# Turning the keys of heads 1 to 5 with VectorE and SBUF-to-SBUF transfers in a hybrid decoder block on eight cores

## The chip, the cores and the metric

One Trainium2 chip, all eight cores. Each core runs the same program on its own window of the input: core c computes 128 of the 1024 output tokens and everything before them that these need. The time of a run is the device time of the slowest core, in microseconds (us). Inside a core TensorE multiplies matrices, VectorE and ScalarE do elementwise work, GpSimd a few powers, and SyncE issues nearly all DMA transfers. The engines run their own instruction streams in order and meet at semaphores.

## The reference

One pre-norm layer: a single input projection feeds three groups of heads, whose gated outputs are joined and go through one output projection. The part that matters here is the gated delta rule of six heads (`gdn`), 128 tokens by 128 channels a chunk:

```python
ck = l2_normalize(ck.reshape(bsz, seq, GDN_HEADS, HEAD_DIM))
a_mat = jnp.where(strict, jnp.einsum('bhcid,bhcjd->bhcij', k_beta, k) * decay, 0.0)
u = lax.linalg.triangular_solve(t_mat, v * beta[..., None], ...)
w = lax.linalg.triangular_solve(t_mat, k_beta * jnp.exp(gc)[..., None], ...)
def step(s, inp):
    v_new = u_c - jnp.einsum('bhld,bhde->bhle', w_c, s)
    s = s * gl_c[..., None, None] + jnp.einsum('bhld,bhle->bhde', k_c, v_new)
```

`k_c` is wanted in two layouts: channels on partitions for products with the state, tokens on partitions for the update of the state and for the norm of each key.

## The kernel before, in words

The sequence is cut into 8 chunks of 128 tokens (`NC`). TensorE runs one long list of projections in "units" (`project`, lines 1596 and 1602, three fp32r products per term), and the steps of the heads are threaded through it: `plan` gives each step of a head a number of projection ticks that go ahead of it (`fill`). So the order on TensorE is written out ahead, and a step that is not ready stops the projections behind it too.

A head h (`gdn(h)`) first inverts its triangular blocks (`inverted`, the levels b4 to t6), then runs the recurrence: for each chunk c three TensorE products, `ks` (L2016, key times state), `y` (L2022, inverse times rhs) and `up` (L2035, transposed key times zed), with a VectorE operation behind each: rhs (L1534), zed (L1537), state (L1546, for c = 0 a copy, L1544). Chunk 7 has no state of its own. Between these VectorE prepares head h+1 (`next_steps`): at c = 0 the last tap of the value convolution (`conv_tap`, L1131), at c = 1 the mLSTM norm of the head before, at c = 2 `m_start`, at c = 3 `key_squares` (L1224, which waits for all eight `g_sq` of ScalarE), at c = 4 `scales`, from c = 5 on `pairs`. It also takes quarters of the weight split (`w_lo`, L1058), each of which waits for ScalarE's `w_hi` (L743).

In the same recurrence TensorE makes the decays of head h+1 after c = 0 (`decays`, L1732), turns its keys after c = 2 (`keys`, L1743: eight 128x128 transposes into PSUM), and multiplies keys by keys after c = 4 (`key_pairs`, L1753). ScalarE copies the turned keys out (L842, two 128x512 copies into `fks`, which is the tile `even` or `odd`) and takes a Square with a sum for each of the 8 chunks (L846); behind these in its queue stand the copies that free the projection banks (L781, L782), the value gate (L830) and the next `w_hi`. TensorE's `project` waits until the unit two before the next one is copied out.

SyncE waits in order too: in `loads(units)` for the projection units whose weights may be overwritten, in `cut_out` for the cut blocks of the next head.

Of the kernel before, what the change touches and what calls it, by code (L numbers as in the profile page):

```python
# [19 lines left out]
ACT = mybir.ActivationFunctionType  # L20
# [3 lines left out]
P = 128  # L24
# [28 lines left out]
DECAYS, TURN, PRODUCTS = 0, 2, 4  # L53
# [4 lines left out]
LEAD = 8  # L58
# [181 lines left out]
def build(nc, x, live, away, mem, norm_g, w_in, conv_w, a_log, dt_bias, gdn_g, i_bias, f_bias, mlstm_g,  # L240
          mem_g, w_kv, w_out, final_g, out, cut, inverse):
    ctx = ExitStack()
    with ctx:
# [114 lines left out]
        def early(name, shape, dt=F32):  # L358
# [53 lines left out]
            unit_done unit_out  # L412
            g_tab g_gu g_decay g_exp g_exu g_tap g_conv g_silu g_kt g_fk g_sq g_sse g_rk g_w g_kk g_pair g_vt g_nv
            q_conv q_silu q_turned q_sq q_pair q_sse q_rq
            g_zero g_cut g_cut_out g_blocks g_binv g_binv_out g_back g_mt0 g_a g_x g_b g_m g_c g_mt g_ks g_r g_y g_z g_up g_s g_qs g_cq g_att g_o g_osq g_oms g_ors g_done
            m_fed m_state m_gu m_exp m_sig m_turned m_kq m_pair m_pm m_num m_car m_hs m_hsq m_ms m_rs m_out
            x_qt x_qc x_sc x_nb x_p x_pt x_pc x_o x_out
            z_silu x_silu mixed t_turned t_hi t_lo o_y o_sq o_ms o_rs o_out o_gain o_last o_st o_loaded
# [72 lines left out]
        def _(sp):  # L491
# [95 lines left out]
            for h in range(GH):  # L587
                cum = plan(h)
                loads(cum["d1"][1] if h else last_unit(4))
                sp.wait_ge(S["g_binv"], h + 1)  # L590
                sp.dma_start(inverse, b_inv[:, :, :]).then_inc(S["g_binv_out"], 16)
                if h == 0:
                    loads(last_unit(5))
                sp.wait_ge(S["g_binv_out"], 16 * (h + 1))
                sp.dma_start(by_rows[:, :, :], by_tokens(inverse)).then_inc(S["g_back"], 16)
                if h == 0:
                    sp.wait_ge(S["g_back"], 16)
                loads(cum["s6"][1])
                if h + 1 < GH:
                    cut_out(h + 1)  # L600
# [106 lines left out]
        def _(act):  # L707
# [129 lines left out]

            def keys(h):

                for half in range(2):  # L840
                    act.wait_ge(S["g_kt"], 2 * h + half + 1)
                    act.activation(fks[h % 2][:, 4 * half:4 * half + 4, :],  # L842
                                   ps[:, key_bank(h) + half, :].rearrange("p (c t) -> p c t", c=4), ACT.Copy).then_inc(S["g_fk"], 1)
                for c in range(NC):
                    act.wait_ge(S["g_fk"], 2 * h + c // 4 + 1)
                    act.activation(raw[:, 0, LEAD + c * P:LEAD + (c + 1) * P], fks[h % 2][:, c, :], ACT.Square,  # L846
                                   accum_out=sm[:, 0, c:c + 1]).then_inc(S["g_sq"], 1)


# [186 lines left out]
        def _(dve):  # L1036
# [405 lines left out]
            def last_steps(c):  # L1442
# [11 lines left out]
                if c == 7:  # L1454
                    m_norm(MH - 1)

            def next_steps(h, c):

                if c == 0:
                    conv_tap(h + 1, 1, 3)  # L1460
                if c == 1 and h:
                    m_norm(h - 1)
                if c == 2:
                    m_start(h)
                if c == 3:
# [126 lines left out]
        def _(pe):  # L1592
# [144 lines left out]
            def keys(h):  # L1737

                pe.wait_ge(S["g_silu"], 2 * h + 1)
                pe.wait_ge(S["g_exp"], 2 * h + 2)  # L1740
                for half in range(2):
                    for c in range(4 * half, 4 * half + 4):
                        mm = pe.transpose(ps[:, key_bank(h) + half, (c % 4) * P:(c % 4 + 1) * P], kcs[h % 2][:, c, :],  # L1743
                                          ident[:, :])
                    mm.then_inc(S["g_kt"], 1)

            def key_pairs(h):

                kc = kcs[h % 2]
                for half in range(2):  # L1750
                    pe.wait_ge(S["g_fk"], 2 * h + half + 1)
                    for c in range(4 * half, 4 * half + 4):
                        mm = pe.matmul(ps[:, 4 + half, (c % 4) * P:(c % 4 + 1) * P], kc[:, c, :], kc[:, c, :],  # L1753
                                       start=(c % 4 == 0), stop=(c % 4 == 3), skip_group_check=True)
                    mm.then_inc(S["g_kk"], 1)
# [160 lines left out]
            def gdn(h):  # L1916
# [95 lines left out]
                for c in range(NC):  # L2012
                    fill(h, f"r{c}", cum)
                    if c:
                        pe.wait_ge(S["g_s"], 7 * h + c)
                        pe.matmul(ps[:, 2, 0:P], kc[:, c, :], state[:, :], start=True, stop=True).then_inc(S["g_ks"], 1)  # L2016
                    fill(h, f"y{c}", cum)
                    if c == 0:
                        pe.wait_ge(S["g_mt"], ABOVE * (h + 1))
                    else:  # L2020
                        pe.wait_ge(S["g_r"], 7 * h + c)
                    pe.matmul(ps[:, 3, 0:P], minv_t[:, c, :], vc[:, 0, :] if c == 0 else rhs[:, c % 2, :],  # L2022
                              start=True, stop=True).then_inc(S["g_y"], 1)
                    if c == OWN:
                        if h + 1 < GH:
                            pe.wait_ge(S["g_pair"], 2 * h + 3)
                        else:
                            pe.wait_ge(S["m_hs"], MH)
                        pe.matmul(ps[:, 4, 0:P], qt[:, h % 2, :], state[:, :], start=True, stop=True).then_inc(S["g_qs"], 1)
                    fill(h, f"s{c}", cum)  # L2030
                    pe.wait_ge(S["g_z"], NC * h + c + 1)
                    if c == 0:
                        pe.wait_ge(S["q_pair"], h + 1)
                    if c < OWN:
                        pe.matmul(ps[:, 6, 0:P], fks[h % 2][:, c, :], zed[:, c % 2, :], start=True, stop=True).then_inc(S["g_up"], 1)  # L2035
# [49 lines left out]
```

## Time and profile before

| | us |
|---|---|
| median of 3 runs | 588.96 |
| lowest | 588.85 |
| highest | 647.8 |
| the profiled execution | 585.12 |
| its span, slowest core | 583.1 |
| spans of the 8 cores | 576.4 to 583.1 |

| engine, slowest core | busy us | share of the span |
|---|---|---|
| TensorE products | 546.7 | 94% |
| TensorE weight loads | 493.7 | 85% |
| VectorE | 390.5 | 67% |
| ScalarE | 310.0 | 53% |
| GpSimd | 45.6 | 8% |

The span runs from the first to the last instruction of a core; 2.0 us of the profiled execution lie outside it. The profile marks about 40 us at the end of each core for the output stage, and five recurrences that prepare a next head before that, near 164, 238, 311, 387 and 462 us. Matmul ends are modelled, so starts are the times to read.

### The profile page before, as it was taken

What the parts mean: (1) busy time and instruction counts of PE and PEld (TensorE: products, weight loads), DVE (VectorE), ACT (ScalarE), POOL (GpSimd) and SP (SyncE); (2) the same over time, 40 slices, a digit from 0 to 9 for tenths busy, and PEclk for the clock granted to TensorE, in tenths of its full rate; (3) what the DMA queues carried; (4) which work ended last, traced back from release to release, by engine and by line L of the source; (5) the groups of instructions that cost most, each with busy time, mean ns of one, the idle gap of its engine ahead of it and who ended that gap; (6) DMA issues with size and microseconds to landing.
All of it is one profiled execution on the core that took longest, in us unless ns stands there. A gap on an engine that the chain in (4) does not pass through costs nothing.

```text
span 583.1 us, 11983 instructions; the slowest of 8 cores (576.4 to 583.1 us)
## 1 busy us (share of the span) xinstructions
PE 546.7 (94%) x4883; PEld 493.7 (85%) x4883; DVE 390.5 (67%) x987; ACT 310.0 (53%) x646; POOL 45.6 (8%) x76
## 2 busy tenths in 40 slices
PE   6799989999999999999999999999999999998974
PEld 3567789888999888998899988899888998997864
DVE  3876498727536798447974678655789647766784
ACT  4767564327546166561755716368164763456332
POOL 4411100000001001010010100011000110000001
PEclk9998999999999999999999999999999999998998
DMA  7852054730701525200250053400434302414620
GB/s 187 233 168 74 0 154 145 201 98 2 217 1 30 146 60 147 74 1 13 79 146 2 3 153 81 141 6 2 145 87 125 100 1 72 136 31 146 216 73 36
DMA packets 75576, 54.40 MB, mean 93 GB/s; under 512 B 16561, under 2 KB 73728, under 8 KB 75522
## 3 DMA queue, kind: packets, MB, share of 16 engines
q1 hardware_dynamic: 75378, 53.38, 32.4%
q8 instruction: 38, 0.62, 0.4%
q10 hardware_dynamic: 144, 0.26, 0.1%
q14 instruction: 16, 0.13, 0.1%
HBM read 52.32 MB, written 1.31 MB: 92 GB/s over the span
## 4 chain that ended last, share of the span: by engine, by line
PE 71%; DVE 15%; DMA 5%; ACT 5%; issue 3%; SPq 0%; POOL 0%; POOLq 0%; DVEq 0%; ACTq 0%
PE ps L1602 27%; PE ps L1596 24%; DVE w_lo L1058 6%; PE ps L2022 3%; ACT w_hi L743 2%; PE ps L1753 2%; PE ps L1617 2%; DMA w_raw<-in_w_in 2%; DMA x_in<-in_x 2%; PE ps L2035 1%; PE ps L2001 1%; PE ps L2008 1%; DVE block_step L1358 1%; DVE ex L1242 1%; PE ps L1901 1%
## 5 line engine op out<-in xcount | busy, mean ns | idle before, releaser
L1602 PE MATMUL ps<-w_hi,xn_hi 128*128 128x256 f32 x512 | 152.0, 297 | 0.1
L1602 PE MATMUL ps<-w_lo,xn_hi 128*128 128x256 f32 x512 | 147.9, 289 | 0.0
L1602 PE MATMUL ps<-w_hi,xn_lo 128*128 128x256 f32 x512 | 147.7, 288 | 0.0
L1058 DVE TENSOR_TENSOR w_lo<-w_raw,w_hi 128x512 fp32r<-128x512 f32 x172 | 111.5, 683 | 10.3 <-ACT w_hi L743 9.8
L1602 PEld LDWEIGHTS ps<-w_hi,xn_hi 128*128 128x128 f32 x512 | 97.4, 190 | 1.4 <-DVE w_lo L1058 0.8
L1602 PEld LDWEIGHTS ps<-w_lo,xn_hi 128*128 128x128 f32 x512 | 97.5, 190 | 0.3
L1602 PEld LDWEIGHTS ps<-w_hi,xn_lo 128*128 128x128 f32 x512 | 97.3, 190 | 0.6
L1596 PE MATMUL ps<-xn_hi,w_hi 128*128 128x512 f32 (+1 forms) x240 | 90.4, 377 | 1.4 <-DVE w_lo L1058 1.4
L1596 PE MATMUL ps<-xn_lo,w_hi 128*128 128x512 f32 (+1 forms) x240 | 89.7, 374 | 0.0
L1596 PE MATMUL ps<-xn_hi,w_lo 128*128 128x512 f32 (+1 forms) x240 | 89.7, 374 | 0.0
L743 ACT ACTIVATE w_hi<-w_raw 128x2048 fp32r<-128x2048 f32 (+1 forms) x44 | 82.3, 1876 | 7.2 <-DMA w_raw<-in_w_out 5.3
L1596 PEld LDWEIGHTS ps<-xn_hi,w_hi 128*128 128x128 f32 x240 | 45.4, 189 | 9.6 <-DVE w_lo L1058 2.5
L1596 PEld LDWEIGHTS ps<-xn_hi,w_lo 128*128 128x128 f32 x240 | 45.5, 190 | 7.5
L1596 PEld LDWEIGHTS ps<-xn_lo,w_hi 128*128 128x128 f32 x240 | 45.4, 189 | 6.9
L1537 DVE TENSOR_SCALAR zed<-ps,sm 128x128 f32<-128x128 f32 x48 | 16.8, 351 | 48.2 <-PE ps L2022 48.2
L766 ACT ACTIVATE raw<-ps 128x512 f32<-128x512 f32 x24 | 14.3, 597 | 54.4 <-PE ps L1596 54.4
L781 ACT ACTIVATE kend<-ps,wend 128x128 f32<-128x128 f32 x42 | 15.2, 363 | 49.8 <-PE ps L1602 49.8
L1131 DVE SCALAR_TENSOR_TENSOR kc<-raw,params,kc 128x1024 f32<-128x1024 f32 x18 | 23.1, 1283 | 7.6 <-ACT kc L825 7.2
L2022 PE MATMUL ps<-rhs,minv_t 128*128 128x128 f32 x84 | 18.2, 298 | 8.8 <-DVE rhs L1534 8.5
L1358 DVE SCALAR_TENSOR_TENSOR block_step<-b_pairs,b_inv 64x15 f32<-64x15 f32 (+7 forms) x90 | 17.8, 198 | 11.0 <-DMA b_pairs<-cut 8.1
L1546 DVE SCALAR_TENSOR_TENSOR state<-state,tab,ps 128x128 f32<-128x128 f32 x36 | 12.5, 348 | 18.1 <-PE ps L2035 17.9
L775 ACT ACTIVATE own<-ps 128x256 f32<-128x256 f32 x16 | 6.1, 384 | 34.8 <-PE ps L1602 34.8
(330 smaller groups left out, 1041.5 us busy)
## 6 DMA issues: line engine op xcount, KB each, us to landing
w_raw<-in_w_in SPq DMA_DIRECT2D x19, 1024.0 KB, 6.3
w_raw<-in_w_in SPq DMA_DIRECT2D x24, 512.0 KB, 5.4
x_in<-in_x SPq DMA_DIRECT2D x8, 512.0 KB, 9.3
w_raw<-in_w_mem_kv SPq DMA_DIRECT2D x4, 1024.0 KB, 7.8
w_raw<-in_w_out SPq DMA_DIRECT2D x8, 512.0 KB, 4.5
w_raw<-in_w_out SPq DMA_DIRECT2D x4, 640.0 KB, 4.8
x_in<-in_mem SPq DMA_DIRECT2D x2, 512.0 KB, 5.4
w_raw<-in_w_out SPq DMA_DIRECT2D x4, 256.0 KB, 4.9
```

The costliest lines, as they stand in the source:

```text
L743: act.activation(w_hi[:, s % RING, :, cols], w_raw[:, s % RING, :, cols], ACT.Copy).then_inc(w_hi_done, 1)
L766: act.activation(raw[:, b, LEAD + half * HALF:LEAD + (half + 1) * HALF], ps[:, bank, :], ACT.Copy)\
L781: act.activation(kend[:, part % 2, :], ps[:, bank, 0:P], ACT.Copy, scale=wend[:, n, part:part + 1])
L1058: ins = dve.tensor_tensor(low, w_raw[at], w_hi[at].bitcast(F32), ALU.subtract)
L1131: ins = dve.scalar_tensor_tensor(out=dst, in0=raw[:, b, FIRST + tap:FIRST + tap + SEQ], scalar=params[:, col:col + 1], in1=dst, op0=ALU.mu ...
L1358: chain.done(dve.scalar_tensor_tensor(out=step, in0=column, scalar=-1.0, in1=row, op0=ALU.mult, op1=ALU.mult))
L1537: dve.tensor_scalar(zed[:, c % 2, :], ps[:, 3, 0:P], sm[:, late_row(h) if c < OWN else weight_row(h), c:c + 1], None, ALU.mult)\
L1546: ins = dve.scalar_tensor_tensor(out=state[:, :], in0=state[:, :], scalar=tab[:, h, T_L, c:c + 1], in1=ps[:, 6, 0:P], op0=ALU.mult, op1=AL ...
L1596: return pe.matmul(dst, (wh, wh, wl)[term][:, k, :], (xh, xl, xh)[term][:, k, :], start=(j == 0), stop=(j == UNIT - 1))
L1602: return pe.matmul(dst, (xh, xh, xl)[term][:, k, :], (wh, wl, wh)[term][:, k, :], start=(j == 0), stop=(j == UNIT - 1))
L1617: pe.matmul(ps[:, 7, 0:P + 1], kend[:, part % 2, :], vx[:, part % 2, :], start=(part == 0), stop=(part == OWN - 1)).then_inc(S["m_fed"], 1)
L2022: pe.matmul(ps[:, 3, 0:P], minv_t[:, c, :], vc[:, 0, :] if c == 0 else rhs[:, c % 2, :], start=True, stop=True).then_inc(S["g_y"], 1)
```

## The change

For heads 1 to 5 the turn moves from TensorE and ScalarE to VectorE and the DMA queue. VectorE transposes the keys in 32x32 blocks in four instructions, two each at c = 0 and c = 1 (`turn_keys`), into `raw[:, 0]`, with the 256 columns ordered so that token d of chunk c stands at 8 d + c. SyncE then moves the sixteen 32-row blocks to their places in `fks` (`keys_moved`, rows of 1 KB). The last tap of the value convolution goes from c = 0 to c = 2. ScalarE's squares wait for all sixteen transfers (`g_k_moved`, 256 for a head). The squares and the `up` products read the keys of heads 1 to 5 with a step of 8 elements (32 bytes). `key_pairs` no longer waits for ScalarE's copy. Head 0 stays as it was.

```diff
+        turned_k = raw[:, 0, LEAD:]
+        def keys_of(h, c):
+            return fks[0][:, c, :] if h == 0 else flat(fks[h % 2]).rearrange("p (d c) -> p c d", c=NC)[:, c, :]
...
+            def keys_moved(h):
+                sp.wait_ge(S["g_k_turned"], h)
+                turned, moved = turned_k.rearrange("p (b x) -> p b x", b=4), flat(fks[h % 2])
+                for a in range(4):
+                    for b in range(4):
+                        sp.dma_start(moved[32 * b:32 * b + 32, a * 256:(a + 1) * 256], turned[32 * a:32 * a + 32, b, :])\
+                            .then_inc(S["g_k_moved"], 16)
...
+                if h + 1 < GH:
+                    loads(cum["s0"][1])
+                    keys_moved(h + 1)
                 loads(cum["s6"][1])
...
+                if h:
+                    act.wait_ge(S["g_k_moved"], 256 * h)
+                for half in range(2 if h == 0 else 0):
+                    act.wait_ge(S["g_kt"], half + 1)
...
-                    act.activation(raw[:, 0, LEAD + c * P:LEAD + (c + 1) * P], fks[h % 2][:, c, :], ACT.Square,
+                    act.activation(raw[:, 0, LEAD + c * P:LEAD + (c + 1) * P], keys_of(h, c), ACT.Square,
...
+            def turn_keys(h, half):
+                dve.wait_ge(S["g_decay"], 2 * h + 2)
+                dve.wait_ge(S["g_silu"], 2 * h + 1)
+                for b in (2 * half, 2 * half + 1):
+                    ins = dve.transpose(turned_k[:, 256 * b:256 * (b + 1)].rearrange("p (j c) -> p c j", c=NC),
+                                        kcs[h % 2][:, :, 32 * b:32 * b + 32])
+                if half == 1:
+                    ins.then_inc(S["g_k_turned"], 1)
...
-                if c == 0:
+                if c < 2:
+                    turn_keys(h + 1, c)
+                if c == 2:
                     conv_tap(h + 1, 1, 3)
...
-                    pe.wait_ge(S["g_fk"], 2 * h + half + 1)
+                    if h == 0:
+                        pe.wait_ge(S["g_fk"], half + 1)
...
-                        pe.matmul(ps[:, 6, 0:P], fks[h % 2][:, c, :], zed[:, c % 2, :], start=True, stop=True).then_inc(S["g_up"], 1)
+                        pe.matmul(ps[:, 6, 0:P], keys_of(h, c), zed[:, c % 2, :], start=True, stop=True).then_inc(S["g_up"], 1)
...
-                    if c == TURN and h + 1 < GH:
-                        keys(h + 1)
```

On VectorE, in the recurrence of head 1, from the state of chunk 0 to that of chunk 2, before:

```order
L1544 COPY state<-ps 128x128
L1131 SCALAR_TENSOR_TENSOR vc_103<-raw,params,vc_103 128x1024
L1534 SCALAR_TENSOR_TENSOR rhs<-ps,tab,vc_110 128x128
L1537 TENSOR_SCALAR zed<-ps,sm 128x128
L1546 SCALAR_TENSOR_TENSOR state<-state,tab,ps 128x128
L1295 TENSOR_TENSOR sm<-sm 128x1
L1297 SCALAR_TENSOR_TENSOR own<-mhs,sm,own 128x128
L1534 SCALAR_TENSOR_TENSOR rhs<-ps,tab,vc_110 128x128
L1537 TENSOR_SCALAR zed<-ps,sm 128x128
L1546 SCALAR_TENSOR_TENSOR state<-state,tab,ps 128x128
L1267 TENSOR_SCALAR mdm<-upper,tab 128x128
```

The same place in the changed kernel (line numbers are its own):

```order
L1577 COPY state<-ps 128x128
L1483 STREAM_TRANSPOSE raw<-kc_102 128x8x32 x2
L1567 SCALAR_TENSOR_TENSOR rhs<-ps,tab,vc_110 128x128
L1570 TENSOR_SCALAR zed<-ps,sm 128x128
L1579 SCALAR_TENSOR_TENSOR state<-state,tab,ps 128x128
L1483 STREAM_TRANSPOSE raw<-kc_102 128x8x32 x2
L1316 TENSOR_TENSOR sm<-sm 128x1
L1318 SCALAR_TENSOR_TENSOR own<-mhs,sm,own 128x128
L1567 SCALAR_TENSOR_TENSOR rhs<-ps,tab,vc_110 128x128
L1570 TENSOR_SCALAR zed<-ps,sm 128x128
L1579 SCALAR_TENSOR_TENSOR state<-state,tab,ps 128x128
L1152 SCALAR_TENSOR_TENSOR vc_103<-raw,params,vc_103 128x1024
```

The transposes take the tap's place at c = 0 and come in ahead of the norm at c = 1; the tap now stands behind the state of c = 2.

On ScalarE, in the same recurrence, from the exponentials of the decays to the value gate, before, with the semaphores it waits for:

```order
L835 ACTIVATE ex<-ps 128x512 [waits g_decay] x2
L781 ACTIVATE kend<-ps,wend 128x128 [waits m_fed,unit_done]
L782 ACTIVATE vx<-ps 128x128
L781 ACTIVATE kend<-ps,wend 128x128 [waits m_fed,unit_done]
L782 ACTIVATE vx<-ps 128x128
L842 ACTIVATE even<-ps 128x512 [waits g_kt] x2
L846 ACTIVATE raw,sm<-even 128x128 [waits g_fk] x8
L781 ACTIVATE kend<-ps,wend 128x128 [waits m_fed,unit_done]
```

In the changed kernel:

```order
L853 ACTIVATE ex<-ps 128x512 [waits g_decay] x2
L799 ACTIVATE kend<-ps,wend 128x128 [waits m_fed,unit_done]
L800 ACTIVATE vx<-ps 128x128
L799 ACTIVATE kend<-ps,wend 128x128 [waits m_fed,unit_done]
L800 ACTIVATE vx<-ps 128x128
L867 ACTIVATE raw,sm<-even 128x128 [waits g_k_moved]
L867 ACTIVATE raw,sm<-even 128x128 x7
L799 ACTIVATE kend<-ps,wend 128x128 [waits m_fed,unit_done]
```

The two copies are gone, and the first square waits for the transfers in their place; what stood behind the squares stands behind them still.

On SyncE, between the last weight load ahead of this recurrence and the cut of the next head, the changed kernel has:

```order
L510 DMA w_raw<-in_w_in 128x8x128 [waits unit_done]
L510 DMA w_raw<-in_w_in 128x8x128
L581 DMA even<-raw 32x256 [waits g_k_turned]
L581 DMA even<-raw 32x256 x15
L594 DMA cut<-by_rows 128x8x16 [waits g_cut]
```

The sixteen transfers are new there, and the queue waits for VectorE's transposes ahead of them.

## Rows read from the trace of the kernel before

**Rows 1.** The page: busy time of the engines, and the chain that ended last.
```profile
PE 546.7 (94%) x4883; PEld 493.7 (85%) x4883; DVE 390.5 (67%) x987; ACT 310.0 (53%) x646; POOL 45.6 (8%) x76
PE 71%; DVE 15%; DMA 5%; ACT 5%; issue 3%; SPq 0%; POOL 0%; POOLq 0%; DVEq 0%; ACTq 0%
```

**Rows 2.** Windows: length, busy us (instructions) by engine, clock, DMA share, GB/s.
```profile
238.00:272.00 34.00, 33.33 (x271) 32.41 (x270) 17.36 (x48) 14.38 (x44) 1.65 (x1) 1.00 0.00 1
```

**Rows 3.** Timeline of TensorE, recurrence of head 1: start, duration, engine, line, operation.
```profile
246.66 1.04 PE L1743 MATMUL ps<-ident,kc 128*128 128x128 f32 x8
...
253.04 0.39 PE L2022 MATMUL ps<-rhs,minv_t 128*128 128x128 f32 x2
```

**Rows 4.** Timeline of VectorE, recurrence of head 1, with idle time and its releaser.
```profile
243.35 0.35 DVE L1546 SCALAR_TENSOR_TENSOR state<-state,tab,ps 128x128 f32<-128x128 f32 x1 [0.83 <-PE ps L2035]
...
244.41 0.35 DVE L1534 SCALAR_TENSOR_TENSOR rhs<-ps,tab,vc 128x128 f32<-128x128 f32 x1 [0.26 <-PE ps L2016]
...
251.50 0.16 DVE L1224 TENSOR_SCALAR sm<-sm 128x8 f32<-128x8 f32 x1
...
252.41 0.35 DVE L1534 SCALAR_TENSOR_TENSOR rhs<-ps,tab,vc 128x128 f32<-128x128 f32 x1 [0.55 <-PE ps L2016]
```

**Rows 5.** Line 1387 by itself (ns min/median/max); lines and shapes, two of 1024 elements.
```profile
L1387 DVE STREAM_TRANSPOSE odd<-odd x3: 446/446/447, 116.9 to 443.0; 128x256 f32<-128x256 f32 x3
...
L1256 DVE TENSOR_REDUCE by_rows<-raw 128x128 f32<-128x1024 f32 x5 | 9.7, 1934 | 0.2
...
L1254 DVE TENSOR_TENSOR raw<-ex,block_mask 128x1024 f32<-128x1024 f32 x5 | 6.1, 1218 | 0.0
```

**Rows 6.** Timeline of SyncE's queue: start of an issue, its duration, line.
```profile
20.62 0.35 SPq L548 DMA_DIRECT2D gcol<-in_mlstm_i_bias  x1
21.02 0.38 SPq L548 DMA_DIRECT2D gcol<-in_mlstm_f_bias  x1
...
23.74 0.25 SPq L557 DMA_DIRECT2D param_rows<-in_gdn_norm_g  x1
...
151.39 0.99 SPq L504 DMA_DIRECT2D w_raw<-in_w_in  x2
```

**Rows 7.** Line 591 by itself, 64 KB out of SBUF: from issue to landing.
```profile
DMA to landing us min/median/max: 1.9/1.9/1.9
```

**Rows 8.** Timeline of ScalarE, head 1: first copy, first and last square.
```profile
247.29 1.09 ACT L842 ACTIVATE even<-ps 128x512 f32<-128x512 f32 x2 [1.51 <-PE ps L1743]
248.26 0.31 ACT L846 ACTIVATE raw<-even 128x128 f32<-128x128 f32 x1
...
250.32 0.30 ACT L846 ACTIVATE raw<-even 128x128 f32<-128x128 f32 x1
```

**Rows 9.** Timeline of VectorE, recurrence of head 3: state of c = 1, key squares.
```profile
393.10 0.35 DVE L1546 SCALAR_TENSOR_TENSOR state<-state,tab,ps 128x128 f32<-128x128 f32 x1 [1.04 <-PE ps L2035]
...
402.22 0.16 DVE L1224 TENSOR_SCALAR sm<-sm 128x8 f32<-128x8 f32 x1
```

**Rows 10.** Timelines of VectorE and ScalarE, recurrence of head 4.
```profile
467.78 0.35 DVE L1546 SCALAR_TENSOR_TENSOR state<-state,tab,ps 128x128 f32<-128x128 f32 x1 [0.83 <-PE ps L2035]
...
478.00 0.34 DVE L1534 SCALAR_TENSOR_TENSOR rhs<-ps,tab,vc 128x128 f32<-128x128 f32 x1
...
475.44 1.91 ACT L743 ACTIVATE w_hi<-w_raw 128x2048 fp32r<-128x2048 f32 x1
```

**Rows 11.** Lines and shapes: weight loads of the product with the turned key.
```profile
L2035 PEld LDWEIGHTS ps<-zed,even 128*128 128x128 f32 x42 | 6.5, 189 | 0.0
```

**Rows 12.** Clock in a stretch (windows), and TensorE's timeline before and in it.
```profile
48.00:54.00 6.00, 6.00 (x27) 5.13 (x27) 3.91 (x12) 3.91 (x11) 1.66 (x1) 0.72 0.30 104
...
42.44 1.03 PE L1673 MATMUL ps<-ident,x_tok 128*128 128x128 f32 x8
...
46.73 1.96 PE L1714 MATMUL ps<-pick,gz 48*128 48x24 f32 x16 [0.48 <-ACT gz L752]
...
49.90 1.91 PE L1673 MATMUL ps<-ident,x_tok 128*128 128x128 f32 x8
```

More of the change, by code:

```diff
@@ L414, in build @@
             q_conv q_silu q_turned q_sq q_pair q_sse q_rq
-            g_zero g_cut g_cut_out g_blocks g_binv g_binv_out g_back g_mt0 g_a g_x g_b g_m g_c g_mt g_ks g_r g_y g_z g_up g_s g_qs g_cq g_att g_o g_osq g_oms g_ors g_done
+            g_zero g_cut g_cut_out g_blocks g_binv g_binv_out g_back g_mt0 g_a g_x g_b g_m g_c g_mt g_ks g_r g_y g_z g_up g_s g_k_turned g_k_moved g_qs g_cq g_att g_o g_osq g_oms g_ors g_done
             m_fed m_state m_gu m_exp m_sig m_turned m_kq m_pair m_pm m_num m_car m_hs m_hsq m_ms m_rs m_out
@@ L838, in keys @@
             def keys(h):
[L840 to L843, printed above, removed]
+                if h:
+                    act.wait_ge(S["g_k_moved"], 256 * h)
+                for half in range(2 if h == 0 else 0):
+                    act.wait_ge(S["g_kt"], half + 1)
+                    act.activation(fks[0][:, 4 * half:4 * half + 4, :],
+                                   ps[:, key_bank(0) + half, :].rearrange("p (c t) -> p c t", c=4), ACT.Copy).then_inc(S["g_fk"], 1)
                 for c in range(NC):
-                    act.wait_ge(S["g_fk"], 2 * h + c // 4 + 1)
-                    act.activation(raw[:, 0, LEAD + c * P:LEAD + (c + 1) * P], fks[h % 2][:, c, :], ACT.Square,
+                    if h == 0:
+                        act.wait_ge(S["g_fk"], c // 4 + 1)
+                    act.activation(raw[:, 0, LEAD + c * P:LEAD + (c + 1) * P], keys_of(h, c), ACT.Square,
                                    accum_out=sm[:, 0, c:c + 1]).then_inc(S["g_sq"], 1)
@@ L1749, in key_pairs @@
                 kc = kcs[h % 2]
+                if h:
+                    pe.wait_ge(S["g_silu"], 2 * h + 1)
+                    pe.wait_ge(S["g_exp"], 2 * h + 2)
                 for half in range(2):
-                    pe.wait_ge(S["g_fk"], 2 * h + half + 1)
+                    if h == 0:
+                        pe.wait_ge(S["g_fk"], half + 1)
                     for c in range(4 * half, 4 * half + 4):
```

## The prediction

> **What bounds the kernel now.** I read the page first: TensorE has a product running in 546.7 of 583.1 us, and 71% of the chain that ended last is TensorE's [rows 1]. A window over the recurrence of head 1 says the same of the stretch that the change touches: 33.33 of 34 us busy, clock at its full 2.4 GHz, and the DMA engines at rest [rows 2]. So whatever TensorE no longer issues is worth its length, and any wait of TensorE is lost. VectorE (17.36 us) and ScalarE (14.38 us) have room, but their products are needed at set places: the list of TensorE is written out, and it stops at `y` of a chunk until that chunk's rhs is there. The timelines are the views that decide here, not the sums.
>
> **What is removed.** Eight transposes a head, 1.04 us from 246.66 [rows 3], so 5.2 us in five heads. That is all TensorE can get back. ScalarE loses two copies, 1.09 us a head [rows 8]; it is off the path, so this is worth nothing by itself.
>
> **What is added, in order of time.** Everything below is for the recurrence of head 1, which prepares head 2.
>
> VectorE: a transpose of 256 columns took 446 ns [rows 5], two in a row about 0.82. At c = 0 they stand where a longer tap stood and wait for the decays, which TensorE issues right then; the rhs of c = 1 has its time. At c = 1 two more come behind the state. That state ended at 243.70 (243.35 + 0.35) [rows 4]; I call this time S. The turned keys are there at S + 0.9, with 0.1 for the semaphore. The rhs of c = 2 stood at 244.41 [rows 4] and now comes about 0.6 later; TensorE has a fill ahead of that `y`, and I take 0.2 a head for this and for the tap that now lies behind the state of c = 2.
>
> SyncE: sixteen issues. Its small issues stand 0.40 us apart (20.62, 21.02), the shortest is 0.25 long (23.74), and a pair of weight loads took 0.99 for two [rows 6]. The new ones are small, of 32 rows; I take 0.41 and keep 0.27 and 0.50 as ends. The last begins at S + 0.9 + 15 x 0.41 = S + 7.05. The nearest landing, 64 KB out of SBUF, took 1.9 us [rows 7]: S + 8.95. No load was in flight here (DMA share 0.00 [rows 2]), so the moving itself adds little: the whole head is 512 KB. No other transfer is held back by the new wait, since the loads behind it need later units.
>
> ScalarE: the eight squares took 2.36 us (248.26 to 250.32 + 0.30) [rows 8]. They end at S + 8.95 + 0.1 + 2.36 = S + 11.4.
>
> VectorE again: `key_squares` at c = 3 waits for all eight. Before, it ran at 251.50 [rows 4], S + 7.8. So it is **3.6 us late**, and VectorE takes its instructions in order: behind it stand the second half of this step (the whole step took 0.28), the rhs of c = 4 (0.35), and so TensorE's `y` of c = 4. With 0.1 for a semaphore the product can start 0.75 after key_squares is released, 255.1 + 0.75 = 255.85. It stood at 253.04 [rows 3]: **2.8 us lost**. The 1.04 us saved after c = 2 are in this already: TensorE only comes to the stop sooner and waits 3.8 us.
>
> Other heads: in head 3 the same distance was 402.22 - 393.45 = 8.8 instead of 7.8 [rows 9], which makes key_squares 2.6 late; there is a weight quarter between it and the rhs, so nearly all of it, 2.5, is lost. Heads 0 and 2 have distances between these two; I take 2.9 each. In head 4 the order on ScalarE adds a second delay: the `w_hi` of 475.44 (1.91 us) stands behind the squares, and a quarter of it must be split (0.6) before the rhs of 478.00 [rows 10]. S is 468.13, the squares end at 479.5, a unit's copies take 0.6, `w_hi` 1.9 and the quarter 0.6: the rhs at 482.6, **4.6 late**.
>
> Sum: 2.8 + 2.9 + 2.9 + 2.5 + 4.6 = 15.7, and 1.0 for c = 1 and c = 2, is 16.7 us.
>
> **Reads with a step.** Keys now lie 32 bytes apart for writing (transpose), for ScalarE's squares and for TensorE's weight loads. The trace has one such read: the reduce of 1024 elements that steps over 64 bytes takes 1934 ns, a product over as many in a row 1218 [rows 5], 0.7 ns an element more. For 128 elements of a square that is 0.09 us, eight in a row 0.7 a head; for the last two transposes 0.36. All of it lies on the chain above: 0 to 5.4 us in five heads, and I take 2.7. A weight load of the `up` product took 189 ns, overlapped [rows 11]; seven products a head use two passes each, so 70 loads. At 0.09 more each that is 6.3 us, at nothing 0; I take 1.3, as loads hide behind products in part.
> The Trainium skill (SBUF — State Buffer, "Door 1: The DMA port swizzle") says that SBUF has 16-byte lines and that each access that crosses to a new line pays; by it all three kinds pay, and the sum would stand at the upper ends. The reduce agrees in kind; of ScalarE and TensorE no row shows it.
>
> **The clock.** After 0.48 us of idle time and 1.96 us of sixteen small products from 46.73 the granted clock fell, and a turn of eight that took 1.03 us took 1.91 [rows 12]. Over 48 to 54 us its mean was 0.72, so 0.28 x 6 = 1.7 us were lost (the low level is 1.2 GHz). Each of the new waits is longer than that idle time, and no row shows what one of 3.8 us does alone. I charge 1.7 in four of five heads, 6.8; ends 0 and 8.5.
>
> **The sum.** 16.7 + 2.7 + 1.3 + 6.8 = 27.5. The profiled execution of 585.12 would become 612.6. The median of the runs is 588.96, 3.8 above that execution, and by it the time is 616.5. Between the two I say **615 us**, 4.4% over the median.
>
> **Rivals.**
> 1. *The transfers land in time, and only the saving is left* (not slower). This needs key_squares' 7.8 to hold 0.9 + 15 p + 1.9 + 2.5, with 0.8 us of slack before `y`: p = 0.22 us an issue or less, under the shortest row (0.25 and the gap behind it). Then 5.2 us come back, and c = 1 and c = 2 cost about 1: 585. Against it: every issue of SyncE. Chance 5%, with "faster by over 2%" 1%.
> 2. *The issues are fast, no penalty for the step, no fall of the clock.* At p = 0.27 each head is 15 x 0.14 = 2.1 us better: 16.7 - 10.5 = 6.2, or 595. For it: the 0.25 row, which moves one row only. With half of the other costs it ends near 600. 17%.
> 3. *The forecast.* 60%.
> 4. *The issues or the step cost more.* At p = 0.50 15 x 0.09 x 5 = 6.8 us more, and the reads with a step at their upper ends 7.7 more: 629. For it: 0.99 for two large ones, and the reduce. 18%.
> The Trainium skill (DMA: Bandwidth & Descriptors, "Rules for kernel authors") tells to put many small transfers together, as under 64 KB mostly overhead is paid. These carry 32 KB each. By that rule sixteen transfers cost by their number, as in cases 3 and 4, against rival 1; here rows of 64 KB that took 1.9 us agree that the bytes hardly count.
>
> **Range and chances.** 598 to 630: it leaves out rival 1, the half of rival 2 in which no other cost is added, and a corner of case 4. A difference of 2% is about what a measurement of this kernel can tell from none; that is 600.7 us. Cases 3 and 4 lie above it (78%), rivals 1 and 2 below (21% within 2%), faster 1%.
>
> **What would show each step.** No L1743 work after head 0, and the `up` of c = 2 followed by projections at once. Sixteen issues on SyncE, about 0.41 apart, beginning 0.9 after the state of c = 1, the last landing about 9 us after that state. ScalarE idle before its first square, released by a DMA. VectorE idle 3 to 4 us before key_squares, released by a square; TensorE idle as long before the `y` of c = 4, longer in head 4. Squares of 0.31 us or longer, weight loads of 189 ns or longer. A clock of 0.5 for some us behind each stop. The prediction falls if the issues stand 0.2 us apart, or if key_squares finds its sums ready.

## The result, and the profile after

The changed kernel takes **644.84 us** (median of 4 runs, 642.09 to 646.62), and its time stands to that of the kernel before as **1.0946** (95% interval 1.0875 to 1.1017). I had said 615 us, 598 to 630: the direction was right, the size was not. In some executions, whatever the kernel, the cores of one die run at a lower granted clock and the time is longer; medians here are of all executions, and the ratios leave these out. The profiled execution took 642.09 us, with a span of 640.3 us on its slowest core, against 583.1 [rows 1].

The page of the changed kernel, busy times and the chain that ended last:

```profile
PE 564.9 (88%) x4843; PEld 510.3 (80%) x4843; DVE 401.0 (63%) x1007; ACT 309.9 (48%) x636; POOL 43.8 (7%) x76
...
PEclk9988999999969999889999699997999987999998
...
PE 66%; DVE 11%; SPq 8%; ACT 6%; DMA 4%; issue 4%; POOL 0%; POOLq 0%; DVEq 0%; ACTq 0%
```

TensorE has 40 instructions fewer and is busy 18 us longer. SyncE's queue, 0% of the chain before [rows 1], is 8% of it now, and the line of the clock dips once a head.

The waits (engine, what it waited for: us in sum, times, longest). Here and below, "before" and "after" are the kernel before and the changed one. Before:

```profile
PE ps L2022 <- DVE rhs L1534: 8.5, 13, 1.6
```

After:

```profile
PE ps L2059 <- DVE rhs L1567: 47.1, 18, 9.4
DVE sm L1245 <- ACT raw L867: 42.9, 6, 8.2
```

The stop that I forecast is there. In the recurrence of head 1 the timelines of VectorE, SyncE, ScalarE and TensorE show its whole course (start, duration, engine, line, operation, idle time and its releaser):

```profile
254.74 0.35 DVE L1579 SCALAR_TENSOR_TENSOR state<-state,tab,ps 128x128 f32<-128x128 f32 x1 [1.07 <-PE ps L2072]
255.00 1.17 DVE L1483 STREAM_TRANSPOSE raw<-kc 128x256 f32<-128x256 f32 x2
...
256.20 10.42 SPq L581 DMA_DIRECT2D even<-raw  x16
...
267.92 0.43 ACT L867 ACTIVATE raw<-even 128x128 f32<-128x128 f32 x1 [10.76 <-DMA even<-raw]
268.35 0.41 ACT L867 ACTIVATE raw<-even 128x128 f32<-128x128 f32 x1
...
271.36 0.17 DVE L1245 TENSOR_SCALAR sm<-sm 128x8 f32<-128x8 f32 x1 [8.18 <-ACT raw L867]
...
272.04 0.80 PE L2059 MATMUL ps<-rhs,minv_t 128*128 128x128 f32 x2 [7.24 <-DVE rhs L1567]
```

S, the end of the state of chunk 1, is 254.74 + 0.35 = 255.09. The sixteen issues begin at S + 1.1 and take 10.42 us, 0.65 each. The first square starts at S + 12.8, and `key_squares` runs at S + 16.3, where it ran at S + 7.8 before [rows 4]. It is 8.5 us late, not 3.6.

**Where the 57 us are.** VectorE's rhs comes once a chunk, so the distances between its starts divide the kernel into steps. Head 1 before: 248.78, 252.41, 257.70 for chunks 3, 4 and 5, so 3.63 and 5.29 us. Summed in this way over heads 0 to 4, on the slowest core of each kernel:

| from rhs to rhs, us | before | after | difference |
|---|---|---|---|
| chunk 1 to 2 | 17.8 | 21.7 | +3.9 |
| 2 to 3 | 22.4 | 21.6 | -0.8 |
| **3 to 4 (the stop)** | 20.9 | 58.5 | **+37.6** |
| **4 to 5 (behind it)** | 26.0 | 38.3 | **+12.3** |
| 5 to 6, and 6 to 7 | 42.4 | 44.4 | +2.0 |
| between the heads | 249.1 | 248.9 | -0.2 |
| head 5, chunk 1 to 7 | 22.7 | 24.3 | +1.6 |
| sum | 401.2 | 457.7 | +56.4 |

These are the slowest cores. On all eight the stop takes 57.4 to 59.2 us after and 20.9 before; between the heads the cores take 246.4 to 249.0 before and 248.6 to 251.7 after, so on the average core some 2 us lie there too, and what makes them is not shown.

Head 5 prepares no next head: its 1.6 us over six steps are the reads with a step, 0.27 us a step; where the keys lie in a row (e2, below) head 5 takes 22.8 us. The step from chunk 4 to 5 has no new wait of that length. The windows of head 1 say what it has (length, busy us by engine, granted clock, DMA share, GB/s). Before, chunk 3 to 4 and 4 to 5:

```profile
248.78:252.41 3.63, 3.63 (x33) 3.63 (x32) 1.32 (x6) 3.61 (x17) 0.67 (x1) 1.00 0.00 0
252.41:257.70 5.29, 5.29 (x48) 5.29 (x47) 2.23 (x9) 3.80 (x7) 0.98 (x1) 1.00 0.00 0
```

After:

```profile
260.38:271.64 11.26, 4.33 (x33) 3.91 (x31) 1.32 (x6) 3.72 (x18) 0.03 (x1) 0.82 0.12 32
271.64:279.50 7.86, 7.46 (x41) 7.46 (x42) 2.22 (x10) 5.06 (x8) 1.62 (x1) 0.61 0.00 0
```

TensorE is busy in 7.46 of the second 7.86 us with fewer products than before, at a mean clock of 0.61: most of the step runs at the low level of 1.2 GHz. The sixteen products of `key_pairs` show it singly:

```profile
275.23 3.18 PE L1790 MATMUL ps<-kc 128*128 128x128 f32 x16
```

In a kernel whose clock held (e7, below) they took 1.95.

### The profile page after: what moved, and what is told of

Read it like the earlier page. It is cut to its first block, busy times and chain, and to the rows that moved or that the text cites. A ratio compares the mean times of both kernels' runs of the same rounds, so it can differ in the third digit from the quotient of the medians.

```text
span 640.3 us, 12003 instructions; the slowest of 8 cores (633.4 to 640.3 us)
## 1 busy us (share of the span) xinstructions
PE 564.9 (88%) x4843; PEld 510.3 (80%) x4843; DVE 401.0 (63%) x1007; ACT 309.9 (48%) x636; POOL 43.8 (7%) x76
## 4 chain that ended last, share of the span: by engine, by line
PE 66%; DVE 11%; SPq 8%; ACT 6%; DMA 4%; issue 4%; POOL 0%; POOLq 0%; DVEq 0%; ACTq 0%
PE ps L1629 25%; PE ps L1635 21%; SPq L581 7%; DVE w_lo L1079 5%; PE ps L2072 2%; PE ps L1790 2%; PE ps L2059 2%; ACT raw L867 2%; DMA w_raw<-in_w_in 2%; ACT w_hi L761 1%; PE ps L1650 1%; PE ps L1938 1%; PE ps L2045 1%; DMA x_in<-in_x 1%; DVE ex L1263 1%
## 5 line engine op out<-in xcount | busy, mean ns | idle before, releaser
L1635 PE MATMUL ps<-w_hi,xn_hi 128*128 128x256 f32 x512 | 154.5, 302 | 0.0
L1635 PE MATMUL ps<-w_lo,xn_hi 128*128 128x256 f32 x512 | 149.6, 292 | 0.0
L1635 PE MATMUL ps<-w_hi,xn_lo 128*128 128x256 f32 x512 | 149.2, 291 | 0.0
L1635 PEld LDWEIGHTS ps<-w_hi,xn_hi 128*128 128x128 f32 x512 | 99.6, 195 | 1.0 <-DVE w_lo L1079 0.2
L1635 PEld LDWEIGHTS ps<-w_lo,xn_hi 128*128 128x128 f32 x512 | 99.5, 194 | 0.3
L1635 PEld LDWEIGHTS ps<-w_hi,xn_lo 128*128 128x128 f32 x512 | 98.9, 193 | 0.5
L761 ACT ACTIVATE w_hi<-w_raw 128x2048 fp32r<-128x2048 f32 (+1 forms) x44 | 82.2, 1874 | 12.9 <-DMA w_raw<-in_w_out 9.0
L2059 PE MATMUL ps<-rhs,minv_t 128*128 128x128 f32 x84 | 21.1, 336 | 47.6 <-DVE rhs L1567 47.1
L2059 PEld LDWEIGHTS ps<-rhs,minv_t 128*128 128x128 f32 x84 | 13.8, 206 | 53.6 <-DVE rhs L1567 53.5
```

Of the source, the lines that this page charges most:

```text
L761: act.activation(w_hi[:, s % RING, :, cols], w_raw[:, s % RING, :, cols], ACT.Copy).then_inc(w_hi_done, 1)
L1635: return pe.matmul(dst, (xh, xh, xl)[term][:, k, :], (wh, wl, wh)[term][:, k, :], start=(j == 0), stop=(j == UNIT - 1))
```

## The experiments

Each time below is a median; the ratio is to the kernel before, run on the same chip. "Wait for rhs" is TensorE's, as in the rows above: 8.5 us before, 47.1 after.

| | us | ratio (95%) | wait for rhs |
|---|---|---|---|
| after | 644.84 | 1.0946 (1.0875 to 1.1017) | 47.1 |
| e1 step alone | 600.46 | 1.0204 (1.0163 to 1.0245) | 12.9 |
| e2 keys in a row | 634.8 | 1.0775 (1.0732 to 1.0818) | 45.5 |
| e3 two queues | 622.0 | 1.056 (1.0518 to 1.0603) | 27.7 |
| e4 half a chunk earlier | 625.95 | 1.0651 (1.06 to 1.0703) | 27.7 |
| e5 all three | 594.14 | 1.0085 (1.0049 to 1.012) | 14.1 |
| e7 filler | 642.43 | 1.0943 (1.0891 to 1.0995) | 25.4 |
| e8 longer filler | 635.93 | 1.0818 (1.0753 to 1.0883) | 14.7 |
| e6 squares wanted later | 603.61 | 1.0283 (1.0233 to 1.0334) | 18.0 |
| e9 issued first | 599.01 | 1.0173 (1.0127 to 1.0219) | 15.9 |
| e10 turned early | 594.03 | 1.0092 (1.0056 to 1.0127) | 14.7 |

**The step: e1 and e2.** e1 is the kernel before, in which only the layout of the keys of heads 1 to 5 changes:

```diff
+        def stepped(h):
+            return fks[0][:, :, :] if h == 0 else flat(fks[h % 2]).rearrange("p (d c) -> p c d", c=NC)
...
-  pe.matmul(ps[:, 6, 0:P], fks[h % 2][:, c, :], zed[:, c % 2, :], ...)
+  pe.matmul(ps[:, 6, 0:P], stepped(h)[:, c, :], zed[:, c % 2, :], ...)
```

> The kernel before with one thing of the change: ScalarE's copies write the turned keys of heads 1 to 5 with a step of 8 elements, and the squares and the up products read them so. TensorE still turns them; no transfers. Theory A (the step costs TensorE about 0.25 us a product: 254.07 to 254.46 in the trace of after against 242.93 to 243.07 before): 35 products give 8.7 us, the squares become 0.41 apart instead of 0.29, and about 1 us a head of that reaches key_squares, which had little room: 598 to 603 us. Theory B (weight loads hide behind products, the 55 us are all stops and clock): within 2 us of before.

600.46 us: 2% for the step alone. e2 does the reverse; the changed kernel keeps its turn, but the keys lie in a row, and so the transfers move pieces of 128 bytes instead of 1 KB:

```diff
-  dve.transpose(turned_k[...].rearrange("p (j c) -> p c j", c=NC), ...)
+  dve.transpose(turned_k[...].rearrange("p (c j) -> p c j", c=NC), ...)
...
-  sp.dma_start(moved[32 * b:32 * b + 32, a * 256:(a + 1) * 256], turned[32 * a:32 * a + 32, b, :])
+  sp.dma_start(moved[32 * b:32 * b + 32, :, 32 * a:32 * a + 32], turned[32 * a:32 * a + 32, b, :, :])
```

> The changed kernel, but VectorE writes its transposes in a row and the transfers carry 8 pieces of 128 bytes a row instead of one of 1 KB, so that all reads of the keys are in a row as before. Still sixteen transfers from SyncE. Theory A (step is one of three costs): loads give back 8.7, transposes 0.2 each and squares 0.12 each shorten the stop by about 1.4 us a head, 7 in all, and with the clock 626 to 630 us. Theory B (issues and stops alone): 637 or more. If issues cost by their pieces, the train grows above 0.65 us an issue and the time stays near 644.

634.8 us, 10 below the changed kernel and between the two expectations: less than B's 637, and 5 above A's 630. The groups by line (count | busy us, mean ns of one | idle before), after:

```profile
L1483 DVE STREAM_TRANSPOSE raw<-kc 128x256 f32<-128x256 f32 x20 | 11.8, 671 | 3.2 <-PE ps L1765 3.2
L2072 PEld LDWEIGHTS ps<-zed,odd 128*128 128x128 f32 x42 | 11.7, 326 | 1.1 <-DVE zed L1570 1.1
L867 ACT ACTIVATE raw<-odd 128x128 f32<-128x128 f32 x24 | 9.9, 415 | 27.5 <-DMA odd<-raw 27.5
```

And in e2:

```profile
L1483 DVE STREAM_TRANSPOSE raw<-kc 128x256 f32<-128x256 f32 x20 | 7.7, 421 | 3.2 <-PE ps L1765 3.2
L867 ACT ACTIVATE raw<-odd 128x128 f32<-128x128 f32 x24 | 7.1, 294 | 26.9 <-DMA odd<-raw 26.9
L2072 PEld LDWEIGHTS ps<-zed,odd 128*128 128x128 f32 x42 | 6.9, 202 | 1.1 <-DVE zed L1570 1.0
```

The step costs all three engines: 0.25 us a transpose, 0.12 a square, 0.12 a weight load. On TensorE it shows in the time from an `up` product to the product behind it. Before:

```profile
242.93 0.38 PE L2035 MATMUL ps<-zed,odd 128*128 128x128 f32 x2
243.07 0.37 PE L1602 MATMUL ps<-w_lo,xn_hi 128*128 128x256 f32 x1
```

After:

```profile
254.07 0.63 PE L2072 MATMUL ps<-zed,odd 128*128 128x128 f32 x2
254.46 0.36 PE L1635 MATMUL ps<-w_lo,xn_hi 128*128 128x256 f32 x1
```

0.39 us where it was 0.14, and the product behind is a projection that needs nothing from `up`. The rule of the Trainium skill that I weighed (SBUF — State Buffer, "Door 1: The DMA port swizzle", each access to a new 16-byte line pays) agrees with these three pairs of rows; the sum should have stood at its upper ends. e2 also tells what an issue costs, in the rows of line 581 (ns min/median/max). After:

```profile
L581 SPq DMA_DIRECT2D odd<-raw x48: 527/591/604, 171.0 to 522.5; - x48
...
DMA to landing us min/median/max: 1.8/1.9/3.0
```

In e2:

```profile
L581 SPq DMA_DIRECT2D odd<-raw x48: 594/595/729, 171.3 to 520.4; - x48
...
DMA to landing us min/median/max: 1.9/1.9/3.0
```

Eight times as many pieces, and neither the issue (591 and 595 ns) nor the landing is noticeably longer. The train of issues is paid by the number of transfers, not by their pieces.

**The train of issues: e3 and e4.** e3 gives eight of the sixteen to ScalarE's queue; e4 leaves all on SyncE, but issues the eight of the first two column blocks at chunk 0, as soon as these are transposed.

```diff
 # e3, ahead of ScalarE's squares
+  act.wait_ge(S["g_k_turned"], h)
+  for a in range(2, 4):
+      for b in range(4):
+          act.dma_start(moved[32 * b:32 * b + 32, a * 256:(a + 1) * 256], turned[32 * a:32 * a + 32, b, :])
 # e4, SyncE
-  for a in range(4):
-      for b in range(4):
-          sp.dma_start(...)
+  for b in range(4):
+      if b % 2 == 0:
+          sp.wait_ge(S["g_k_turned"], 2 * h - 1 + b // 2)
+      for a in range(4):
+          sp.dma_start(...)
```

> The changed kernel, but ScalarE, which sits idle there, issues eight of the sixteen transfers on its own queue; SyncE issues the other eight. Theory T (the train of issues is the wait): the last issue begins 7 x 0.65 us after the first instead of 15 x 0.65, so key_squares comes 5.2 us sooner in each head: 26 us less, and a shorter stop lets the clock fall for a shorter time: 612 to 618 us. Theory M (the movement or the landing of 512 KB is the wait, or the two queues share one generator): 640 or more, with issues on each queue 1.2 us apart or landings late.

> The changed kernel, but the eight transfers whose columns VectorE has turned at c = 0 are issued then, and only the other eight wait for c = 1. Theory T: of the train of 9.8 us about 4.2 move ahead of the state of c = 1, since a chunk takes that long; key_squares comes 4.2 to 5.2 us sooner: 617 to 624 us. Theory M (landing of the last bytes decides, whatever the order): 640 or more.

622.0 and 625.95 us. Both missed the expected range by a few us on the slow side, and both went most of the way: TensorE's wait falls from 47.1 to 27.7 us in either, by 3.9 us a head where 4.2 to 5.2 were expected. In e3 ScalarE's issues took 598 ns and SyncE's 576 to 582 (medians), so two queues issued side by side at no loss of speed; in e10, below, where nine and seven stand side by side, single ones took up to 2.25 us.

**All three together: e5.** Keys in a row, the first half at chunk 0, and two queues (SyncE 6 and 4, ScalarE 2 and 4).

> The changed kernel with all three: keys in a row (pieces of 128 bytes), the first eight transfers issued at c = 0 (six by SyncE, two by ScalarE), the other eight at c = 1 (four and four). If issues stand 0.65 us apart, the last begins 1.1 + 2.0 us after the state of c = 1 and lands 1.9 later; the squares (2.4) end 7.4 to 7.6 us after that state, where key_squares stood at 7.8 to 8.8 before. Theory T: no stop, no fall of the clock; the 1.04 us a head of TensorE come back against about 1 us at c = 1 and c = 2: 585 to 590 us, level with before. If pieces of 128 bytes make each issue longer (1.0 us), key_squares is 1 to 2 us late: 594 to 600.

594.14 us: 51 of the 56 us are gone. It still missed the expected 585 to 590. On its slowest core, head 1:

```profile
251.64 0.31 ACT L876 ACTIVATE raw<-even 128x128 f32<-128x128 f32 x1 [4.92 <-DMA even<-raw]
...
254.12 0.17 DVE L1255 TENSOR_SCALAR sm<-sm 128x8 f32<-128x8 f32 x1 [2.12 <-ACT raw L876]
...
259.24 0.69 DVE L1089 TENSOR_TENSOR w_lo<-w_raw,w_hi 128x512 fp32r<-128x512 f32 x1 [1.60 <-ACT w_hi L769]
```

The state of chunk 1 ended at 244.64, so `key_squares` runs at S + 9.5, still 1.7 late, and the weight copy behind the squares is late as well. These rows are not the whole rest: between the heads the eight cores of e5 take 247.4 to 253.8 us, against 246.4 to 249.0 before, and the cause of that is open.

**The clock: e7 and e8.** The changed kernel, with products that nobody reads on TensorE where it only waits, ahead of `y` of chunk 4:

```diff
+  if c == 4 and h + 1 < GH:
+      for _ in range(22):                       # e8: (31, 26, 26, 28, 37)[h]
+          pe.matmul(ps[:, 3, 2 * P:3 * P], kc[:, c, :], kc[:, c, :], start=True, stop=True)
```

> The changed kernel, and on TensorE, in heads 0 to 4, 22 products of 128x128 into an unused part of a bank ahead of the y of chunk 4, where TensorE only waits. They are about 0.25 to 0.28 us each at full clock, 5.4 to 6.2 us a head, and fit into stops of 6 to 9 us; nobody reads them. Theory T (each stop lets the clock fall to 1.2 GHz for 7 to 10 us of each head, and the slow products behind the stop cost 2 to 3 us a head): the clock stays near full in these stretches, the stops themselves stay, and the time comes to 628 to 634. Rival R (the low clock is only read while TensorE has little to do and costs nothing): 642 to 646, as without the filler. If the fillers are longer than the stops the time is above 645.

> The kernel of e7 with more of the unread products, so that they reach nearly to the end of each stop: 31, 26, 26, 28 and 37 in heads 0 to 4 in place of 22. In e7 the clock fell all the same in heads 0, 3 and 4 of core 0, where TensorE still waited about 3 us behind the filler (185.75: 3.25), and chunk 4 to chunk 5 took 7.89, 6.97 and 7.89 us; in heads 1 and 2 it stayed at 1.00 and they took 5.44 and 5.40. Theory T (the low clock behind a stop costs 2.4 us a head, and only an idle rest of a stop brings it): chunk 4 to chunk 5 takes 5.4 to 5.6 in all five heads, the mean clock is 0.99 or more, and the time falls by 8 to 12 us against the changed kernel: 631 to 637. Rival R (the fall costs nothing in the end, since ScalarE's weight copy ends last there anyway, or the filler delays the end of the stop): the clock stays up and the time stays at 640 to 645.

e7 took 642.43 us, and its ratio is that of the changed kernel. Taken alone, this would have said that the clock costs nothing. But on its core 0 the clock held in two stops of five only; windows of head 0, where it fell, and of head 2, where it did not, chunk 4 to 5:

```profile
185.36:193.25 7.89, 7.50 (x41) 7.50 (x42) 3.41 (x11) 6.22 (x8) 0.98 (x1) 0.60 0.00 0
...
352.76:358.16 5.40, 5.01 (x41) 5.01 (x42) 3.50 (x11) 5.37 (x6) 0.98 (x1) 1.00 0.01 3
```

The same 41 products took 7.50 us at a clock of 0.60 and 5.01 at 1.00. The filler also made the stops themselves longer: chunk 3 to 4 takes 60.3 us in five heads of core 0, against 58.5. TensorE still waited 3.25 us behind the filler of head 0 and 1.96 behind that of head 1, where the clock held:

```profile
185.75 0.80 PE L2062 MATMUL ps<-rhs,minv_t 128*128 128x128 f32 x2 [3.25 <-DVE rhs L1567]
...
270.16 0.49 PE L2062 MATMUL ps<-rhs,minv_t 128*128 128x128 f32 x2 [1.96 <-DVE rhs L1567]
```

e8 fills nearly to the end, and takes 635.93 us. Chunk 4 to 5 comes to 28.3 us in five heads on its slowest core against 38.3 after, while the stops stay as long (58.4 against 58.5). Over all eight cores chunk 4 to 5 takes 26.9 to 28.3 us in e8 and 34.7 to 38.6 after. So **the low clock costs about 8 to 10 us**: 10.1 by the steps, 8.9 by the medians, 7.5 by the two ratios, whose intervals just touch. The kernel that does more work is faster by that much. Theory T held in the time, and e7 was too weak a dose. It missed in one head: in head 1 of core 0 TensorE waited 2.34 us behind the filler, and the clock still fell in part (0.75 over chunk 4 to 5, 6.76 us), so the true price may be a little higher.

**What is left: e6, e9, e10.** e6 is e5 with `key_squares` at chunk 4, the scales at chunk 5, and ScalarE's value gate ahead of the squares. e9 issues ScalarE's four transfers ahead of that gate. e10 is e5 with all four transposes at chunk 0, SyncE issuing nine and ScalarE seven transfers, and the gate ahead of the squares in heads 1 and 4 only.

```diff
 # e6 (and e9), VectorE
-                if c == 3:
+                if c == 4:
                     key_squares(h + 1)
-                if c == 4:
+                if c == 5:
                     scales(h + 1)
 # e9, ScalarE; in e6 the transfers stand inside keys()
+                    moved_part(act, h + 1, 1, ACT_PART[1])
+                    conv_gate(h + 1, 1)
                     keys(h + 1)
                     advance(cum[f"s{TURN + 1}"][1])
-                    conv_gate(h + 1, 1)
 # e10, VectorE
-                if c < 2:
-                    turn_keys(h + 1, c)
+                if c == 0:
+                    turn_keys(h + 1)
```

> The kernel of e5 (rows in a row, first half of the transfers one chunk early, two queues), and two changes of order. VectorE asks for the squares (key_squares) behind the state of chunk 4 and not of chunk 3, with the scales one chunk later too; ScalarE takes the value gate ahead of the squares and not behind them. In e5 key_squares came at S + 9.5 (S is the end of the state of chunk 1), 1.7 us after its place in the kernel before, TensorE's waits for rhs were 14.1 us in sum against 8.5, and a weight quarter waited 1.6 us for a weight copy that stood behind the squares. Theory T (what is left in e5 is the same stop, made by squares that are wanted before they are there): now the squares end near S + 9.5 and are wanted near S + 12.4, so nothing waits for them; waits for rhs 8 to 10 us, and the 5.2 us of turns come back less about 2 us in chunks 1 and 2: 581 to 586. Rival R (the cost has moved to what follows the squares: scales and pairs come later and values or the cut of the next head wait): waits for rhs fall but the time stays at 590 or more, with new waits for ex or for the cut blocks.

> The kernel of e6, with ScalarE's four transfers of the second half issued ahead of the value gate and not behind it. In e6 the gate waited for VectorE's tap (254.11), and the transfers, the squares and the copies of two projection units behind it came 6 us later than in e5: TensorE waited 2.03 us for vx in head 1 and the w_hi came late again. Theory T: the transfers go out as in e5, the gate fits into the time in which ScalarE waits for them anyway (4.92 us in e5), the squares end near S + 9.5 and are wanted near S + 12.4, and the next w_hi follows 2.5 us sooner than in e5: waits for rhs 8 to 11 us, 581 to 587. Rival R (something else behind the later squares ends last, such as the copies of the projection units that wait behind the squares, or scales and pairs at chunk 5): 590 or more, with TensorE's waits on vx, kend or ex in place of rhs.

> The kernel of e5, but VectorE transposes all four blocks of columns at chunk 0, so that no transfer waits for the state of chunk 1; SyncE then issues nine transfers and ScalarE seven, all behind one semaphore; the value gate goes ahead of the squares in heads 1 and 4, where ScalarE has time ahead of them. key_squares stays at chunk 3. Worked out from rows of e5 with S the end of the state of chunk 1: the four transposes end near S - 1.6, the ninth issue of SyncE begins 8 x 0.62 later and lands 1.9 after that, S + 5.5, the seventh of ScalarE near S + 3.0 with its landing at S + 4.9 to 5.5, and eight squares of 0.29 end at S + 8.0. The place of key_squares is S + 7.8. Theory T (the time from the first issue to the last landing is all that the moved turn costs): VectorE's wait at key_squares is under 0.5 us in heads 0 to 3, TensorE's waits for rhs come to 8 to 10 us (8.5 before), the 5.2 us of turns come back less about 2 us at chunk 1 and the clock stays up: 583 to 588, ratio 0.99 to 1.00. Rival R (the same rows moved onto ScalarE's queue hold back its copies of the projection units and of the weights): the stop goes and a wait for vx or for w_lo comes, 590 to 596.

603.61, 599.01 and 594.03 us: theory T missed three times, and the times are those of rival R, by which the wait moves. In e6 ScalarE could not issue its four transfers until the gate was done, which waited for VectorE's tap. Everything behind came late, and TensorE waited for a projection bank:

```profile
254.11 2.60 ACTq L441 DMA_DIRECT2D even<-raw  x4
258.06 0.31 ACT L876 ACTIVATE raw<-even 128x128 f32<-128x128 f32 x1 [2.89 <-DMA even<-raw]
...
260.97 0.49 PE L1659 MATMUL ps<-vx,kend 128*128 128x129 f32 x2 [2.03 <-ACT vx L808]
```

In e9 the stop at chunk 4 is gone but for head 4, where chunk 3 to 4 takes 7.1 us and took 4.8 (21.7 us in five heads, 20.9 before), but chunk 4 to 5 and 5 to 6 take 30.7 and 26.8 where they took 26.0 and 23.6: scales stand at chunk 5 now, and the copies of the projection units wait behind the squares. In e10 `key_squares` finds its sums ready in heads 0, 2 and 3 of core 0, and waits 1.55 us in head 1 and 0.80 in head 4. Even so chunk 1 to 4 of head 0 takes no less than before. The timeline of VectorE in e10, heads 0 and 1 of core 0:

```profile
171.84 1.28 DVE L1165 SCALAR_TENSOR_TENSOR vc<-raw,params,vc 128x1024 f32<-128x1024 f32 x1
173.04 0.28 DVE L1301 TENSOR_SCALAR mdm<-upper,tab 128x128 f32<-128x128 f32 x1
173.51 0.69 DVE L1092 TENSOR_TENSOR w_lo<-w_raw,w_hi 128x512 fp32r<-128x512 f32 x1 [0.20 <-ACT w_hi L768]
174.12 0.34 DVE L1579 SCALAR_TENSOR_TENSOR rhs<-ps,tab,vc 128x128 f32<-128x128 f32 x1
...
248.52 1.28 DVE L1165 SCALAR_TENSOR_TENSOR vc<-raw,params,vc 128x1024 f32<-128x1024 f32 x1
249.71 0.28 DVE L1301 TENSOR_SCALAR mdm<-upper,tab 128x128 f32<-128x128 f32 x1
249.91 0.35 DVE L1579 SCALAR_TENSOR_TENSOR rhs<-ps,tab,vc 128x128 f32<-128x128 f32 x1
```

Head 1 of the kernel before, from the mask to the same rhs:

```profile
247.12 0.28 DVE L1267 TENSOR_SCALAR mdm<-upper,tab 128x128 f32<-128x128 f32 x1
248.78 0.35 DVE L1534 SCALAR_TENSOR_TENSOR rhs<-ps,tab,vc 128x128 f32<-128x128 f32 x1 [1.38 <-PE ps L2016]
```

In head 1 the tap of 1.28 us, moved to chunk 2, fills the slack ahead of the rhs of chunk 3, where 1.38 us were idle before. Chunk 2 to 3 takes 4.10 us where it took 4.37: TensorE has 1.04 us less to do in it, and only 0.27 comes back. In head 0 the tap takes the slack too, but the last wait there is not its own: the weight quarter behind it waits 0.20 us for ScalarE's `w_hi`, and chunk 2 to 3 takes 5.00 us where it took 4.50. No kernel here is faster than the one before: the moved turn, with its issues spread and its keys in a row, is 0.9% slower (1.0085, 1.0049 to 1.012).

## Why the prediction failed, point by point

- **What bounds the kernel, and where it would stop**: right. The wait is at `key_squares` and so at `y` of chunk 4, released by ScalarE's squares, these by a DMA, behind a train of sixteen issues. It is longest in head 4 (TensorE waits 9.4 us), where the weight copy stands behind the squares.
- **15 issues at 0.41**: this step failed, and it is the largest. They came 0.65 us apart (591 ns and a gap of 0.06), beyond my upper end of 0.50. 15 x 0.24 = 3.6 us a head, 18 us in five. I took the distance of the smallest issues in sight, in a kernel whose rows had no transfer out of SBUF into SBUF; those that I had bounded it from were of another kind. The kernel before had a nearer row, of line 591, whose landing I used and whose issue I did not:

```profile
L591 SPq DMA_DIRECT2D inverse<-b_inv x6: 456/456/467, 102.1 to 512.0; - x6
```

With a gap of 0.05 that is 0.51 us, at my upper end already. e3 and e4 halve the train and take the wait from 47.1 to 27.7 us.
- **Landing 1.9**: right, 1.9.
- **Transposes**: the first issue began at S + 1.1, not S + 0.9; each transpose took 0.67 us, where I had 0.45 and 0.18 for the step.
- **Squares 2.36 a head, with 2.7 us in all for the step**: 0.41 each and 3.4 a head. 1.0 us a head more, 5 in all; the upper end of 5.4 was for squares and transposes together, and 3.5 of it for the squares.
- **Weight loads, 1.3 us with an upper end of 6.3**: failed. The loads went from 189 ns [rows 11] to 326, but what counts is how much later the product behind `up` starts: 0.39 us (254.07 to 254.46) where it was 0.14 (242.93 to 243.07). 0.25 us for 35 products is 8.7 us. I had the loads hide behind products in part; they do not, since even a projection that needs nothing from `up` starts 0.25 us later, and head 5 shows 0.27 us a step with nothing else changed. e1 and e2 put the whole price of the step at 10 to 12 us, where I had 4.0.
- **The clock, 6.8 us, ends 0 and 8.5**: under-sized. On the slowest core it falls at each of the five stops, and it costs about 8 to 10 us (e8). The window from which I took 1.7 a head held one short idle time [rows 12]; behind these longer stops it cost up to 2.5 (7.86 or 7.89 against 5.40).
- **The 5.2 us of turns**: I had them back inside the stop, which was right for this kernel. In rival 1, where transfers are in time, I had them come back in full. e9 and e10, with the stop (nearly) gone, do not show that; in head 1 e10's timeline puts the moved tap in their place. That this is the cause in every head was not tried.
- **The sum.** With 0.65 in place of 0.41 (+18), 8.7 in place of 1.3 (+7.4), 5 in place of 2.7 (+2.3) and 9 in place of 6.8 (+2), the 615 becomes about 645. The terms were the right ones, and their prices were taken from rows of another kind: issues and weight loads came out above their upper ends, squares and clock at or near theirs. The sum is a little kinder than the runs: 8.7 and 5 make 13.7 for the step, and e1 and e2 measured 10 to 12.

Rival 4 (629 us, 18%) had the right mechanism with both prices too low; rivals 1 and 2 needed issues of 0.22 and 0.27 us.

## What to carry to other kernels

A transfer costs its queue's engine a time for each issue, here 0.6 us whether it moves its 32 KB as 32 rows of 1 KB or as 256 pieces of 128 bytes. Take that time from the row of the most similar transfer: in the kernel before, issues of other kinds took 0.25 to 0.62. Many small transfers behind one semaphore are a serial chain of issues; count them before the bytes, spread them over queues, and start them at the first half of the data. Where a layout puts a step into an operand, look what stands behind its reader in the queue: here every product behind `up` started later. And stops as long as these, 7 to 9 us, are paid twice, once as idle time and once as slow products behind them.

## What was not expected of the hardware

- An issue of 32 partitions, SBUF to SBUF, takes 0.59 us on SyncE and 0.60 on ScalarE (medians), also when both issue at once; one of 256 pieces takes 0.60 to 0.64. Single ones took up to 1.5 us in the changed kernel and 2.25 in e10.
- Reading fp32 weights with a step of 32 bytes makes a 128x128 load 326 ns instead of 189 to 202, and lets the next product start 0.25 us later. A transpose that writes with that step takes 671 ns instead of 421.
- Unread products in a stop made a kernel faster, by about 8 to 10 us: behind an idle time of 7.24 us (head 1, after) the clock fell to its low level, and where the stop was filled but for 1.96 us (e7) it stayed at 1.00. Filled but for 2.34 us (e8) it still fell in part.
